# Recurrence of an RWKV-7 layer: the kt and centring transposes ahead of the merges, the bonus in one piece ahead of the residual

### Which function is being tuned?

```python
def step(S, inp):
    r_t, w_t, k_t, v_t, kk_t, a_t = inp
    sa = jnp.einsum('bhvk,bhk->bhv', S, -kk_t)
    S = (S * w_t[:, :, None, :]
         + sa[..., None] * (kk_t * a_t)[:, :, None, :]
         + v_t[..., None] * k_t[:, :, None, :])
    y_t = jnp.einsum('bhvk,bhk->bhv', S, r_t)
    return S, y_t
...
mean = jnp.mean(y, axis=-1, keepdims=True)
...
y = y + jnp.sum(r_h * k_h * r_k.astype(f32), axis=-1, keepdims=True) * v_h
```

### What was edited?

TensorE's program alone changes. The kt transposes move from behind the level 4 merge to between the level 4 product and that merge, with their wait for `tok` 2. The centring transposes move in the same way at level 5, with their waits for `tok` 4 and for v. The bonus, before in two halves on either side of the residual, becomes one piece ahead of it.

```diff
-            def bonus(f, pairs_of):
-                for j in pairs_of:
+            def bonus(f):
+                for j in range(KT):
                     for g in range(2):
                         R = rows(g)
                         last = pe.matmul(two(4)[R, j, :], rk_cols[R, j, :], rk[R, j, :], start=True, stop=True,
                                          skip_group_check=True)
-                if j == KT - 1:
-                    f.did(last, "bonus")
+                f.did(last, "bonus")
...
                 if f:
                     products(f, 4)
-                    merges(f, 4)
                     f.need("tok", 2)
                     turn(f, kt)
+                    merges(f, 4)
                 if b:
                     b.need("ginv")
                     b.did(spread(lambda P, i: spread_g[P, i, :], ginv, 4), "gspread")
                 if f:
                     products(f, 5)
-                    merges(f, 5)
                     f.need("tok", 4)
                     pe.wait_ge(s_in_v[f.t % 2], 16 * (f.t // 2 + 1))
                     turn_centred(f)
+                    merges(f, 5)
                     f.need("rk")
                     if b:
                         b.need("yn")
-                    bonus(f, range(KT // 2))
+                    bonus(f)
                     residual(f)
-                    bonus(f, range(KT // 2, KT))
                     refined(f)
```

### What does the profiler show before the change?

How to read it: one execution, slowest core, us unless ns; L and a number is a source line. 1 busy time by engine, 2 the same in 40 slices (tenths; PEclk the granted TensorE clock), 3 DMA queues, 4 the chain that set the end, 5 groups by cost and what they waited for, 6 DMA issues and landing times. The chain is left out here.

```text
span 3305.9 us, 79029 instructions
## 1 busy us (share of the span) xinstructions
PE 2919.4 (88%) x35086; PEld 2413.0 (73%) x35086; DVE 1608.2 (49%) x2641; ACT 1098.2 (33%) x2020; POOL 564.9 (17%) x379
## 2 busy tenths in 40 slices
PE   4599999999848888888887988999799997999699
PEld 1488888888528787877776767888677886777487
DVE  3523233342347777776763672222277302777672
ACT  2223332221544554454452441111122112556310
POOL 0222222210012322332320120000000001034231
PEclk8799999999879999898897999999899998999899
DMA  5213341211363323332314741011112215223672
GB/s 163 80 48 102 105 120 68 74 67 48 118 206 86 105 77 90 99 90 76 99 29 151 227 138 33 32 38 38 32 64 70 77 59 197 79 75 98 220 238 86
DMA packets 339816, 322.65 MB, mean 98 GB/s; under 512 B 13935, under 2 KB 257007, under 8 KB 337824
## 3 DMA queue, kind: packets, MB, share of 16 engines
q1 hardware_dynamic: 312528, 263.55, 25.9%
q10 hardware_dynamic: 23904, 46.16, 4.0%
q0 software_dynamic: 3056, 8.05, 1.0%
HBM read 199.77 MB, written 122.64 MB: 98 GB/s over the span
## 5 line engine op out<-in xcount | busy, mean ns | idle before, releaser
L343 PE MATMUL pj_ps<-pj_x_hi,pj_w_hi 128*128 128x512 f32 x1024 | 401.6, 392 | 69.7 <-DVE pj_x_lo L298 61.6
L343 PE MATMUL pj_ps<-pj_x_lo,pj_w_hi 128*128 128x512 f32 x1024 | 400.0, 391 | 0.0
L343 PE MATMUL pj_ps<-pj_x_hi,pj_w_lo 128*128 128x512 f32 x1024 | 400.0, 391 | 0.0
L343 PEld LDWEIGHTS pj_ps<-pj_x_hi,pj_w_hi 128*128 128x128 f32 x1024 | 193.3, 189 | 113.8 <-DVE pj_x_lo L298 62.9
L277 POOL TENSOR_TENSOR pj_x<-h 128x512 f32<-128x512 f32 x128 | 168.1, 1314 | 577.2 <-DVE pj_x_lo L298 513.3
L298 DVE TENSOR_TENSOR pj_x_lo<-pj_x,pj_x_hi 128x512 fp32r<-128x512 f32 x128 | 89.2, 697 | 357.1 <-ACT pj_x_hi L353 357.1
L343 PEld LDWEIGHTS pj_ps<-pj_x_hi,pj_w_lo 128*128 128x128 f32 x1024 | 193.2, 189 | 40.6
L343 PEld LDWEIGHTS pj_ps<-pj_x_lo,pj_w_hi 128*128 128x128 f32 x1024 | 193.5, 189 | 40.0
L2192 DVE CUSTOM_DVE_ANT_0 wa_sc<-wa_sps,wa_table 128x256 f32<-128x256 f32 (+2 forms) x384 | 124.1, 361 | 145.1 <-PE wa_sps L2123 145.0
L1668 PE MATMUL cv_ps<-h_hi,cv_w_hi 128*128 128x512 f32 x512 | 158.7, 391 | 20.8 <-DVE cv_w_lo L1711 20.8
L1668 PE MATMUL cv_ps<-h_lo,cv_w_hi 128*128 128x512 f32 x512 | 158.4, 391 | 0.0
(11 more groups left out here) (260 smaller groups left out, 6427.3 us busy)
## 6 DMA issues: line engine op xcount, KB each, us to landing
proj<-pj_out ACTq DMA_DIRECT2D x128, 256.0 KB, 2.5
pj_w<-w_in SPq DMA_DIRECT2D x32, 512.0 KB, 4.1
proj<-lr_out SPq DMA_DIRECT2D x32, 512.0 KB, 4.7
no_w<-w_out SPq DMA_DIRECT2D x32, 512.0 KB, 5.4
partial<-wa_ob SPq DMA_DIRECT2D x48, 264.0 KB, 2.1
mo_part<-partial SPq DMA_DIRECT2D x16, 792.0 KB, 9.4
wa_vt<-v_rows SPq DMA_DIRECT2D x43, 260.0 KB, 3.5
h<-xT SPq DMA_DIRECT2D x8, 1024.0 KB, 13.0
```

What stands on the lines that cost most here:

```text
L343: mm = pe.matmul(ps[i][:], wp, xp, start=k == 0 and m == 0, stop=k == KT - 1 and m == len(parts) - 1)
```

### What were the times without the change?

| what | value |
|---|---|
| profiled execution, its own time | 3308.0 us |
| its span | 3305.9 us |
| granted TensorE clock, mean of the span | 0.941 |
| TensorE matmul busy | 2919.4 us (88%) |
| VectorE busy | 1608.2 us (49%) |
| ScalarE busy | 1098.2 us (33%) |
| GpSimd busy | 564.9 us (17%) |
| 1400 to 1500 us, in the recurrence: TensorE, VectorE, ScalarE busy | 83.95, 74.05, 49.77 us |
| its granted clock | 0.98 |
| 1500 to 1600 us: TensorE, VectorE, ScalarE busy | 83.70, 67.55, 45.37 us |
| its granted clock | 0.83 |

### Did it help?

The kernel now needs 1.0% more time.

The changed kernel takes 3343.45 us (median of seven; 3332.02 to 3361.51) against 3308.0 us (median of seven): 1.0104 times the time before, 95% interval 1.0069 to 1.014. It is slower by about 35 us, 1.45 us beyond the upper end of the range.

A forecast was written before the change was run, and what follows sets the result against it. TensorE, which the other engines mostly wait for, was taken as the bound: 2.4 us of new idle time less about 0.65 us of old is 1.75 us a tile, 26 to 28 us over sixteen tiles, giving 3332 us, range 3315 to 3342.

The forecast's parts named there:

- The kt transposes wait for b_tok: Level 4 of each tile: TensorE reaches ScalarE's banks early and idles 1.0 us; the level 4 merge starts 1.4 us later.
- The centring transposes wait for k_tok: Level 5 of each tile: TensorE idles 0.55 us until k_tok is out; the level 5 merge comes 2.9 us later.
- The mask of the residual stands bare: At the residual: the bonus, moved ahead, no longer covers VectorE's 1.29 us mask, leaving 0.85 us of idle time a tile.
- The filled mask waits give back 0.65 us a tile: Levels 4 and 5: transposes fill old TensorE waits, removing about 0.65 us a tile (0.32, 0.23 and 0.1).
- The sum, 26 to 28 us: Recurrence: 2.4 us new idle time less about 0.65 us old, 1.75 us a tile, over sixteen tiles.
- The step that failed: the clock: Recurrence: waits were counted at full clock; in half-clock stretches, the smaller part, some would hide; no size given.

### Why the prediction had the direction and the waits right, and the time too short

The main cause of the outcome: the change puts TensorE's transposes ahead of the merges that the other engines wait for, and both groups of transposes first wait for ScalarE; the bonus no longer covers VectorE's mask of the residual. TensorE then stands idle in up to three more places in each tile, and in that stage its clock is granted at the lower level for longer. In the profiled pair the recurrence grew by 45.0 us: 21.3 us are idle time and 23.7 us are matmuls that run slower.

- **The kt transposes wait for b_tok, 1.0 us a tile.** Right: 15.7 us in 16 waits, 0.98 us each. With this move alone the kernel took 3326.45 us, 18 us more than before; it is the costliest of the three.
- **The centring transposes wait for k_tok, 0.55 us a tile.** Right at full clock, where it is 0.54 us. But it shows in only 11 of 16 tiles, 5.7 us in all. At half clock the work before it takes longer, and k_tok is out by then. This move alone took 3316.65 us, 8 us more than before.
- **The mask of the residual stands bare, 0.85 us a tile.** Right: 14.1 us in 16 waits, 0.88 us each. This move alone took 3320.7 us, 12 us more.
- **The filled mask waits give back 0.65 us a tile.** The total came near, 8.6 + 3.1 us over the recurrence or 0.73 us a tile, in part by luck. The wait for the mask at level 5 was said to be about as long as the 0.32 us at level 4, and the sum then took 0.1 us for it. Before the change it stands in only 6 of 16 tiles, but two of these waits, of 2.0 and 1.9 us, make up 3.9 us of the total.
- **The sum, 26 to 28 us.** As idle time it is somewhat too large: 23.8 us net in the named waits and 21.3 us of all idle time in the recurrence, since the "issue" gaps shrank (58.8 to 55.0 us).
- **The step that failed: the clock.** The sum was made at full clock and took the share of half clock from before, where it could only hide some of the waits; slower matmuls stood in it at nothing. The mean clock fell from 0.941 to 0.931, 72 us more at half clock. The same matmuls took 23.7 us longer in the recurrence and 27.2 us in the whole span. The idle time that was too large in the sum hid part of this, so that the range was missed by only 1.45 us.

One run shows that idle time lowers the clock without the new order, another that filling it brings the clock back. In the kernel before, with its matmuls in their old order and only the two waits for ScalarE put ahead of the merges, the clock fell from 0.940 to 0.935 and the time rose from 3308.01 to 3332.87 us. That is 25 of the 35 us and half of the fall of the clock. In the changed kernel, with its order kept and unused matmuls in its three waits, the clock rose from 0.931 to 0.945 and the time fell from 3343.45 to 3320.32 us, though the transposes were still held by b_tok. The same unused matmuls behind the refining step, where none of the three waits stands, gave 3356.01 us at a clock of 0.9365.

The Trainium skill, page "TensorE: Matmul & The Clock Gate", section "A second HAM failure mode: psum-queue depth-cycling", tells of a kernel in which short idle times between groups of matmuls, with PSUM banks cycled, made the clock swing between its two levels. This case agrees: the clock moved between two levels before the change, the new gaps are at most 1.1 us, and with them the mean clock fell by 0.010.

What stays open: how the loss of clock divides over the three moves. Taken alone they lowered it by 0.002, 0.006 and 0.005, which doesn't follow their idle time (the centring move has the least, 3.6 us net). Whether the new order has a small share of its own is not shown. And added matmuls raised the clock by 0.006 even where they filled none of the three waits, so that these waits aren't all that counts, and that part of the 0.014 that the fill of the waits gave back may be the added work.

### What carries over to other kernels?

Before a piece of independent work is used to fill an engine's wait, compare the time at which that work's own semaphore comes with the time at which the wait it should fill ends: here b_tok came at 1472.67 where the mask had released the merge at 1471.98, so the filler was later than what it filled. Keep on TensorE the filler behind which the longest handover lies: one 1.07 us piece of the bonus covered a 1.29 us mask. And price idle time on TensorE above its length where the granted clock of the stage is already below 1: here the profiled recurrence lost 23.7 us to slower matmuls beside 21.3 us of idle time.

### What did the runs show of the hardware?

In the kernel before with only the two waits for ScalarE put ahead of the merges, the granted clock of 1000 to 1740 us moved from 0.92 to 0.89, with no change to the matmuls. One of its tiles has these two waits:

```profile
1038.83 0.44 PE L1105 MATMUL rw_ps<-rw_w,rw_y 64*64 64x64 f16 x16 [1.06 <-ACT rw_b_tok L810]
...
1043.01 0.44 PE L1105 MATMUL rw_ps<-rw_w,rw_y 64*64 64x64 f16 x16 [0.63 <-DVE rw_w L912]
```

The idle time of its whole span is only 10.7 us more than before, its matmul time 21.9 us. Work that nobody uses, 576 matmul instructions more, made the changed kernel 23 us faster when it stood in its three waits, and 13 us slower when it stood behind the refining step. Executions of one kernel differ by their clock too: the changed one took 3332.02 us at 0.935 and 3361.51 us at 0.925.
